# Projections in 512-column pairs, no work in the masked block of the forgetting attention, and a token shift by copies

**Profile.** One profiled execution on the slowest core, in us unless ns is written; L12 is line 12 of the kernel. 1 busy time (PEld: TensorE's weight loads), 2 busy tenths in 40 slices (PEclk: granted clock), 3 DMA queues, 4 the chain that ended last, 5 costly groups with the idle time before them and its releaser, 6 DMA issues.

```text
span 1359.5 us, 21934 instructions
## 1 busy us (share of the span) xinstructions
PE 1269.7 (93%) x9464; PEld 1205.3 (89%) x9464; DVE 757.0 (56%) x932; ACT 505.3 (37%) x734; POOL 65.9 (5%) x69
## 2 busy tenths in 40 slices
PE   4999999999999999998999999999997899989996
PEld 4998889888999999898989888999997887878875
DVE  4586446354655564684645546555564644655453
ACT  4354313113333334455222123333344553345531
POOL 1002001000000000011010000000001100020000
PEclk9999999999999999999989899999999998999988
DMA  7542212424544444433112435444437224262220
GB/s 285 203 153 94 94 63 88 161 94 186 186 185 185 185 173 158 155 102 112 67 63 94 163 116 217 186 185 185 154 124 191 94 94 155 94 191 94 102 86 31
DMA packets 35738, 188.46 MB, mean 139 GB/s; under 512 B 12112, under 2 KB 13008, under 8 KB 14032
## 3 DMA queue, kind: packets, MB, share of 16 engines
q1 hardware_dynamic: 34080, 175.89, 35.9%
q10 hardware_dynamic: 1440, 8.55, 1.6%
q0 software_dynamic: 144, 2.95, 0.6%
HBM read 182.13 MB, written 5.24 MB: 138 GB/s over the span
## 4 chain that ended last, share of the span: by engine, by line
PE 84%; DVE 6%; ACT 4%; issue 3%; DVEq 1%; DMA 1%; POOLq 0%; POOL 0%; SPq 0%; ACTq 0%
PE bank L975 18%; PE bank L620 18%; PE bank L645 9%; PE bank L991 9%; PE bank L954 4%; PE bank L938 3%; PE bank L1110 3%; PE bank L757 2%; PE bank L730 2%; PE bank L746 2%; DVE in_low L1519 2%; PE bank L858 1%; ACT h_high L1190 1%; ACT in_high L1208 1%; PE bank L866 1%
## 5 line engine op out<-in xcount | busy, mean ns | idle before, releaser
L620 PE MATMUL bank<-in_high,h_high 128*128 128x256 f32 x768 | 228.4, 297 | 29.9 <-DVE in_low L1519 28.7
L620 PE MATMUL bank<-in_low,h_high 128*128 128x256 f32 x768 | 221.5, 288 | 0.0
L620 PE MATMUL bank<-in_high,x_low 128*128 128x256 f32 x768 | 221.1, 288 | 0.0
L1519 DVE TENSOR_TENSOR in_low<-ring,in_high 128x2048 fp32r<-128x2048 f32 x72 | 167.0, 2323 | 90.4 <-ACT in_high L1208 90.1
L620 PEld LDWEIGHTS bank<-in_high,h_high 128*128 128x128 f32 x768 | 151.9, 198 | 33.2 <-issue 18.4
L1208 ACT ACTIVATE in_high<-ring 128x2048 fp32r<-128x2048 f32 x72 | 137.1, 1909 | 82.7 <-PE bank L620 77.1
L620 PEld LDWEIGHTS bank<-in_low,h_high 128*128 128x128 f32 x768 | 151.8, 198 | 0.6 <-issue 0.5
L620 PEld LDWEIGHTS bank<-in_high,x_low 128*128 128x128 f32 x768 | 151.5, 197 | 0.0
L975 PE MATMUL bank<-h_high,gate_split 128*128 128x256 f32 x704 | 129.5, 281 | 4.1 <-DVE gate_split L1882 3.9
L975 PE MATMUL bank<-h_high,up_split 128*128 128x256 f32 x704 | 128.5, 281 | 0.0
L991 PE MATMUL bank<-act_split,down_split 128*128 128x256 f32 x960 | 118.2, 283 | 0.0
(11 more groups left out here) (300 smaller groups left out, 2286.0 us busy)
## 6 DMA issues: line engine op xcount, KB each, us to landing
ring<-w_in_dram SPq DMA_DIRECT2D x72, 1024.0 KB, 4.9
ring<-w_gate_up_dram SPq DMA_DIRECT2D x44, 1024.0 KB, 7.5
ring<-w_down_dram SPq DMA_DIRECT2D x22, 1024.0 KB, 4.8
ring<-w_out_dram SPq DMA_DIRECT2D x16, 1024.0 KB, 6.7
ring<-p_all_dram SPq DMA_DIRECT2D x6, 1024.0 KB, 4.9
x_kept<-scratch ACTq DMA_DIRECT2D x4, 1024.0 KB, 4.2
x<-x_kept ACTq DMA_DIRECT2D x4, 1024.0 KB, 7.9
table<-tables_dram POOLq DMA_DIRECT2D x1, 2882.0 KB, 11.8
```

Source lines behind the costliest of these rows:

```text
L620: last = mm(out, a, b, start=k == 0 and i == 0, stop=k == KT - 1 and i == 2)
L1519: tt(in_low[n % 4][:], ring[:, n % 4, :].rearrange("p (k n) -> p k n", k=KT), in_high[n % 2][:].bitcast(F32), ALU.subtract).then_inc(low.s ...
```

**Old kernel.**

| what | value |
|---|---|
| time, median of 3 runs (range) | 1363.35 us (1360.11 to 1367.96) |
| profiled execution: its time, span | 1361.3 us, 1359.5 us |
| TensorE matmul busy | 1269.7 us, 93% of the span |
| VectorE, ScalarE busy | 757.0 us (56%), 505.3 us (37%) |
| chain that ended last | TensorE 84%, VectorE 6%, ScalarE 4% |
| projection groups (L620) in that chain | 18% |
| TensorE's wait for in_low before L620 | 28.7 us in 7 waits, the longest 18.4 us (at the start) |
| TensorE's wait for exponentials before L746 | 19.6 us in 8 waits |
| DMA | 188.46 MB, mean 139 GB/s |

**Computes.**

```python
def first_block(x, ...):
    for l in range(DEPTH):                                  # 2
        h = _rmsnorm(x, mix_norm[l])
        proj = h @ w_in[l]                                  # retention 1024, forgetting 772, RWKV 1024, gates 3072
        ...
        merged = (gates[:, :, 0] * (y_ret @ p_ret[l]) + gates[:, :, 1] * (y_fox @ p_fox[l])
                  + gates[:, :, 2] * (y_rwkv @ p_rwkv[l]))
        x = x + merged @ w_out[l]
        h = _rmsnorm(x, ffn_norm[l])
        g, u = jnp.split(h @ w_gate_up[l], 2, axis=-1)
        x = x + (jax.nn.silu(g) * u) @ w_down[l]

def _rwkv7_branch(cols, mu, ...):
    prev = jnp.pad(cols[:, :-1], ((0, 0), (1, 0), (0, 0)))  # the token shift
    cols = cols + (prev - cols) * mu
    ...

def _forgetting_attention(q, k, v, log_f):                  # 4 heads, 2 blocks of 128 queries
    ...
        logits = jnp.einsum('bhqd,bhkd->bhqk', qb, k) * scale + cb[..., None] - c[:, :, None, :]
        logits = jnp.where(kpos[None, :] <= qpos[:, None], logits, -jnp.inf)
        p = jax.nn.softmax(logits, axis=-1)
        return jnp.einsum('bhqk,bhkd->bhqd', p, v)

def second_block(x, ...):
    for l in range(DEPTH):                                  # 2
        z = _rmsnorm_2(x, norm_g[l]) @ w_in[l]              # 3328 columns
        ...                                                 # four attentions, 16 query heads
        x = x + mix @ w_out[l]
    return _rmsnorm_2(x, final_g)
```

**Change tried.** Pairs of groups are computed together: each weight set of a token tile now meets 512 columns in one matmul, and a 1 MB load holds half of the rows for 512 columns instead of all rows for 256. This holds for groups 0 to 9 of the first block and 0 to 11 of the second; ScalarE moves a pair out after its second half. In the forgetting attention, queries 0 to 127 no longer meet keys 128 to 255, in scores, mask, maximum, exponential, transposes and values. The shift matrices go; the DMA queue copies the RWKV columns one partition down into `previous`, and VectorE subtracts, multiplies and adds over 2048 elements.

```diff
-    t["dshift"] = (j == i[None] - 1) * 1.0 - (j == i[None])
-    t["carry"] = (j == P - 1) * (i[None] == 0) * 1.0
...
-    t["causal"] = qk(k <= q)
+    t["causal"] = np.delete(qk(k <= q), np.s_[P:S], axis=1)
...
+PAIRED1, PAIRED2 = 10, 12
...
+def seen(t, causal):
+
+    return (slice(0, P), slice(P, P + S))[t] if causal else slice(t * S, t * S + S)
...
+        previous = carve(0, 2048)[0].rearrange("p (t c) -> p t c", t=NT)
...
+                    if n == 7:
+
+                        sp.wait_ge(*g_out.after(l, 4))
+                        sp.wait_ge(*rs_z.after(l, 1))
+                        sp.dma_start(previous[1:P], rw[0:P - 1]).then_inc(rs_d.sem, 16)
+                        sp.dma_start(previous[0:1, 1], rw[P - 1:P, 0]).then_inc(rs_d.sem, 16)
...
-            def token_major(w, out, t, arriving=None):
+            def token_major(w, out, t):
 
                 for k in range(KT):
-                    if arriving is not None and k % 2 == 0:
-                        pe.wait_ge(*arriving(k // 2 + 1))
                     h = [v[:, k, t * P:(t + 1) * P] for v in (h_high, x_low)]
                     for i, (a, b) in enumerate(passes(h, [v[:, k, :] for v in w])):
                         last = mm(out, a, b, start=k == 0 and i == 0, stop=k == KT - 1 and i == 2)
                 return last
 
-            def group(l, g, halves=(0, 1)):
-
-                if 0 in halves:
-                    pe.wait_ge(*in_lo.after(l, g + 1))
-                    if g >= 4:
-                        pe.wait_ge(*g_out.after(l, g - 3))
-                for t in halves:
-                    last = token_major(split_operands(g), bank[g % 4][:, t * 256:(t + 1) * 256], t,
-                                       (lambda k2: norms.low.after(2 * l, k2)) if g == 0 and t == 0 else None)
-                if 1 in halves:
-                    last.then_inc(g_full.sem, 1)
+            def half_pair(n, t, e):
+
+                w = [v[:].rearrange("p k n -> p (k n)").rearrange("p (k n) -> p k n", k=4) for v in split_operands(n)]
+                for k in range(4):
+                    c = n % 2 * 4 + k
+                    if e is not None and n < 2 and t == 0 and k % 2 == 0:
+                        pe.wait_ge(*norms.low.after(e, c // 2 + 1))
+                    h = [v[:, c, t * P:(t + 1) * P] for v in (h_high, x_low)]
+                    for i, (a, b) in enumerate(passes(h, [v[:, k, :] for v in w])):
+                        last = mm(bank[(n - n % 2 + t) % 4][:], a, b, start=c == 0 and i == 0, stop=c == KT - 1 and i == 2)
+                return last
+
+            def group(l, g):
+
+                pe.wait_ge(*in_lo.after(l, g + 1))
+                if g >= 4 and g % 2 == 0:
+                    pe.wait_ge(*g_out.after(l, g - 2))
+                for t in range(NT):
+                    if g < PAIRED1:
+                        last = half_pair(g, t, 2 * l)
+                    else:
+                        last = token_major(split_operands(g), bank[g % 4][:, t * 256:(t + 1) * 256], t)
+                last.then_inc(g_full.sem, 1)
...
-                        pe.wait_ge(*g_out.after(l, g - 3))
+                        pe.wait_ge(*g_out.after(l, 10 if g == 12 else g - 3))
...
-                            last = mm(bank[4 + n % 2][:, t * S:(t + 1) * S], q[:, t * P:(t + 1) * P], k, start=True, stop=True)
+                            c = seen(t, causal)
+                            last = mm(bank[4 + n % 2][:, c], q[:, t * P:(t + 1) * P], k[:, 0:c.stop - c.start], start=True, stop=True)
...
-                        for t in range(NT):
-                            c = (kt * NT + t) * P
-                            last = tp(bank[6][:, c:c + P], w[:, t * S + kt * P:t * S + (kt + 1) * P], ident)
+                        for t in range(kt if causal else 0, NT):
+                            c, i = (kt * NT + t - (kt if causal else 0)) * P, seen(t, causal).start + kt * P
+                            last = tp(bank[6][:, c:c + P], w[:, i:i + P], ident)
...
-                        for kt in range(NT):
-                            c = (kt * NT + t) * P
-                            last = mm(o, a_pt[:, h % 2, c:c + P], v(kt, h), start=kt == 0, stop=kt == 1)
+                        end = t if causal else NT - 1
+                        for kt in range(end + 1):
+                            c = (kt * NT + t - (kt if causal else 0)) * P
+                            last = mm(o, a_pt[:, h % 2, c:c + P], v(kt, h), start=kt == 0, stop=kt == end)
...
-            def rw_difference(l):
-
-                pe.wait_ge(*g_out.after(l, 4))
-                pe.wait_ge(consts_in.sem, 16)
-                pe.wait_ge(*norms.spread_out.after(2 * l, 1))
-                pe.wait_ge(*f_out.after(l, 1))
-                for t in range(NT):
-                    for half in range(2):
-                        o, c = bank[4 + 2 * t + half][:], slice(half * 512, half * 512 + 512)
-                        last = mm(o, tab["dshift"], rw[:, t, c], start=True, stop=t == 0)
-                        if t == 1:
-                            last = mm(o, tab["carry"], rw[:, 0, c], start=False, stop=True)
-                        last.then_inc(rs_d.sem, 1)
...
-                rw_difference(l)
...
-                    if g >= 4:
-                        pe.wait_ge(*b_out.after(l, g - 3))
-                last = token_major(split_operands(g), bank[g % 4][:, t * 256:(t + 1) * 256], t,
-                                   (lambda k2: norms.low.after(2 * DEPTH + l, k2)) if n == 0 else None)
+                    if g >= 4 and g % 2 == 0:
+                        pe.wait_ge(*b_out.after(l, g - 2))
+                if g < PAIRED2:
+                    last = half_pair(g, t, 2 * DEPTH + l)
+                else:
+                    last = token_major(split_operands(g), bank[g % 4][:, t * 256:(t + 1) * 256], t)
...
-                b = bank[g % 4][:].rearrange("p (t c) -> p t c", t=2)
                 if g == 0:
                     sums(2 * l)
+                if g == 1:
                     act.wait_ge(*norms.root.after(2 * l, 1))
-                if g < 4:
-                    scaled(rw[:, :, g * 256:(g + 1) * 256], b, rstd_x).then_inc(g_out.sem, 1)
+                b = bank[g % 4][:].rearrange("p (t c) -> p t c", t=2)
+                if g < PAIRED1:
+                    if g % 2:
+                        to = rw[:, :, (g - 1) * 256:(g + 1) * 256] if g < 4 else rf[:, :, (g - 5) * 256:(g - 3) * 256]
+                        for t in range(NT):
+                            last = f(to[:, t], bank[(g - 1 + t) % 4][:], ACT.Copy, scale=rstd_x[:, t:t + 1])
+                        last.then_inc(g_out.sem, 2)
...
-                        last = f(a_p[:, n % 2, t * S:(t + 1) * S], source(n)[:, t * S:(t + 1) * S], ACT.Exp,
+                        c = seen(t, causal)
+                        last = f(a_p[:, n % 2, c], source(n)[:, c], ACT.Exp,
...
+                    w = seen(1, causal).stop
+                    f(a_pt[:, h % 2, 0:w], bank[6][:, 0:w], ACT.Copy).then_inc(a.pt.sem, 1)
...
+                if g == 1:
                     act.wait_ge(*norms.root.after(2 * DEPTH + l, 1))
-                scaled(z2[:, :, g * 256:(g + 1) * 256], bank[g % 4][:].rearrange("p (t c) -> p t c", t=2), rstd_x)\
-                    .then_inc(b_out.sem, 1)
+                if g == PAIRED2:
+                    scaled(z2[:, :, g * 256:(g + 1) * 256], bank[g % 4][:].rearrange("p (t c) -> p t c", t=2), rstd_x)\
+                        .then_inc(b_out.sem, 1)
+                elif g % 2:
+                    for t in range(NT):
+                        last = f(z2[:, t, (g - 1) * 256:(g + 1) * 256], bank[(g - 1 + t) % 4][:], ACT.Copy, scale=rstd_x[:, t:t + 1])
+                    last.then_inc(b_out.sem, 2)
...
-                        tt(a_s[:, n % 2, :].rearrange("p (t s) -> p t s", t=NT), src.rearrange("p (t s) -> p t s", t=NT),
-                           mask(n), ALU.add)
+                        shaped = [v if causal else v.rearrange("p (t s) -> p t s", t=NT) for v in (a_s[:, n % 2, 0:w], src[:, 0:w])]
+                        tt(*shaped, mask(n), ALU.add)
                         fence()
                         src = a_s[:, n % 2, :]
+                    m = nmax[:, 2 * i:2 * i + 2]
+                    if causal:
+                        for t in range(NT):
+                            last = red(m[:, t:t + 1], src[:, seen(t, causal)], AX.X, ALU.max, negate=True)
+                        last.then_inc(a.mx.sem, 1)
...
+                dve.wait_ge(*f_full.after(l, 1))
+                dve.wait_ge(*x_saved.after(l, 1))
+                nc.vector.memset(previous[0:1, 0], 0.0).then_inc(rs_z.sem, 1)
...
-                dve.wait_ge(*x_saved.after(l, 1))
                 dve.wait_ge(*mu_in.after(l, 1))
-                tmp = [lo, w_ex, w_t1, w_t2]
-                for i in range(4):
-                    dve.wait_ge(*rs_d.after(l, i + 1))
```

(51 more changed lines are left out.)

**After the run.** The kernel now needs 5.1% more time.

The changed kernel takes 1433.47 us (median of 4 runs, 1430.18 to 1435.38) against 1363.4 us before: a ratio of 1.0507, 95% interval 1.0476 to 1.0539. The profiled execution took 1432.22 us, its span 1430.4 us. The forecast was 1341 us.

The account below looks back on a forecast made before the run. The prediction took TensorE, busy for 93% of the span, as the bound nearly everywhere, with VectorE soon limiting the first block's gain. Its terms, 9 + 2 x 5 + 2 x 1.5 = 22 us, gave 1341 us, 1326 to 1355 in 8 cases of 10.

Parts of the forecast that it names:

- With some 5 us for the copies: First block, token shift: the copies take some 5 us, so VectorE's new operations begin about when the old ones did.
- VectorE starting at about the old time and ending 2 us later: First block: VectorE's three long operations end 2 us later, against a TensorE that is 7 us ahead.
- 5 us a layer kept: First block: of about 11 us a layer gained on TensorE, 5 remain because it waits at group 7's split.
- The way named for a slower end: Copies queue behind weight loads, land 8 us late, hold both layers' splits; wide matmuls save nothing: 1372 us; slower by over 0.5%: 0.04.
- the first block's forecast: First block's gain: 2 x 5 us from pairs and token shift, plus 2 x 1.5 us from the masked block.
- Three VectorE operations of 2.29 us each: First block, token shift: eight short VectorE operations, 5.0 us, become three of 2048 elements, about 6.9 us.
- 213 to 227 ns: Paired projections: time of one 512-column matmul where two took 240 ns, saving 13 to 26 ns per pair.
- the 14 to 27: Paired projections: total matmul time saved over 1056 pairs, 14 to 27 us in all.
- 9 us forecast: Second block: gain from pairing, mainly half groups filling the attention, where TensorE seldom waits; taken as 9 us.
- instead of 0.3: Second block: each half group of 2.86 us gets 0.3 us shorter; the first ten gain little.
- the sum: Whole kernel: 9 + 2 x 5 + 2 x 1.5 = 22 us gained.
- the 1 to 2 us that the forecast gave it: First block, forgetting attention: the masked block saves 1 to 2 us a layer, where TensorE waits for exponentials.

**Why the prediction was wrong.**

**The main cause of the slower time is the copy of 127 rows that replaced the shift by matrices: it moved at 26 GB/s, at a DMA share of 0.06, which is one engine of 16, and landed after some 46 us in each layer of the first block, where TensorE then waited up to 43.9 us, 87.5 us in two layers.** With this copy alone put into the kernel before, that kernel took 1441.65 us against 1364.64; with the copy cut into 112 and 15 rows and nothing else altered, the changed kernel fell from 1433 to 1357 us and the copies landed in 5.5 us. The Trainium skill, on the page "DMA: Bandwidth & Descriptors" in the section "Why a DMA increments its semaphore by 16 and not by 1", states that the number of engines is the largest one up to 16 that divides the slowest dimension of both sides, so that 127 partitions get 1 and 128 get 16. The DMA share of 0.06 during the copy agrees, and by that rule 112 rows get 16, which the landing in 5.5 us fits.

**The step that failed: "With some 5 us for the copies".** They took some 46 us. The forecast gave no source for its 5 us; the 1 MB weight loads, of about the same bytes, land in 4.9 us. Those have 128 rows; the copy has 127. The shape was not priced. All that followed for the first block (VectorE starting at about the old time and ending 2 us later, 5 us a layer kept) rested on it. The way named for a slower end was near in place but wrong in cause and size: it had the copies late by 8 us behind weight loads, at 1372 us. They were late by 41 us, and for 26 of the 46 us the DMA was otherwise nearly empty.

**With the copy repaired, the first block's forecast was still too high.** It put the gain of this block at 13 us: 5 a layer, and 3 in all for the narrower attention. With the copy in 112 and 15 rows the second block began at 1004.4 and 1006.3 us in two traces, against 1011.5 before the change: 5 to 7 us earlier. With the shift by matrices it began at 1000.0 us in one trace, 11.5 us earlier, but that run had the highest clock of its ten. Three VectorE operations of 2.29 us each came as said, and TensorE waited for them as said, up to 3.6 us a layer before the transpose of RWKV's low-rank inputs. But a term was missing. After that wait the clock is granted at 0.66 in one trace and the next group takes 8.38 us instead of 5.47. The shift by copies in two pieces and the shift by matrices end equal, at 1357.2 and 1357.6 us, where 10.3 us of difference matmuls had been saved.

**The pairs: they save what the forecast had at its low end, or less.** A 512-column matmul was put at 213 to 227 ns, where two of 256 columns took 240; it took 228 in an unbroken group (5.47 us for 24) and 232 between attention heads (2.78 us for 12). A group of the first block became 0.29 us shorter and a half group of the second 0.08 us; for 20 groups and 48 half groups that is an estimate of 10 us, of the 14 to 27.

**The second block: 9 us forecast, about 3 to 4 measured.** Half groups became 0.08 us shorter instead of 0.3, and what the matmuls saved there, 3.7 us of busy time, came back as 4.3 us more of idle time. With the second block unpaired (and the copy in 112 and 15 rows) the kernel took 1360.04 us against 1357.24 paired, which the intervals do not separate; in runs at one mean granted clock, 0.954 or 0.955, the two are about 4 us apart.

**Missing in the sum: the clock.** The kernel with pairs and narrower attention, but the shift by matrices, took 1347.5 us in a run with a mean granted clock of 0.965, where the kernel before took 1360.1 to 1364.7 (1362.4 in the median of seven): some 15 us. But its clock was 0.956 in the median of its runs, against 0.963 for the kernel before, and the medians, 1357.6 and 1364.6 us, are only 7 us apart. Why its clock is lower stays open. In that trace the narrower attention accounts for 2.5 us a layer (27.3 us before, 24.9 after, in both layers), more than the 1 to 2 us that the forecast gave it; it was not run by itself.

**What to carry to other kernels.**

Before pricing a DMA by its bytes, look at its row count: a copy of 127 rows moved at 26 GB/s where the same bytes as 112 and 15 rows landed in 5.5 us. A DMA share of 0.06 in a stretch in which one transfer runs is the mark of it. In a kernel whose TensorE is busy throughout, a removed piece of its work is worth less than its length when a short wait takes its place, since the group behind the wait may run at a lower clock: here 10.3 us of matmuls went, a wait of 3.6 us came in each layer, and the medians stayed equal.

**What the runs showed of the hardware that was not expected.**

- Behind the slow copy, the issue of the next DMA, of only 4 KB, occupied SyncE for 16.6 us in one layer and 17.2 in the other, so later weight loads left late as well; with 112 and 15 rows the issues took 0.6 to 2.3 us. The four 1 MB weight loads issued behind the slow copy landed after 31.3 us in the median, where 4.9 us was the median of all 72; the chain does not wait for them here.
- With the copy in 112 and 15 rows, 6.3 us in which TensorE was busy for 1.49 us were followed by a group at a granted clock of 0.66. In the shift by matrices, the same group followed without a wait and ran at 1.00, in 5.47 us.
- Twice the columns do not hide what a matmul costs beside them: it took 120 ns for 256 columns and 228 for 512, each with a new set of weights, where 256 and 512 cycles at 2.4 GHz are 107 and 213 ns. That leaves some 13 and 15 ns (an estimate, at one cycle per column); no run separates the weights' part of it.
